# Four slots of 32 tokens to a gather, and weighted sums on four column strips, in a hybrid attention and expert layer

## The chip, the cores and the metric

The kernel runs on one core of one Trainium2 chip. Its five engines, TensorE (PE), VectorE (DVE), ScalarE (ACT), GpSimd (POOL) and SyncE (SP), each take their own instructions in order and wait for one another through semaphores; 16 DMA engines move data between HBM and the on-chip memory. The metric is the device time of one execution in microseconds; less is better.

## What is computed

One layer for 1024 prompt tokens and 32 sample tokens of width 1024, in fp32: a normalised input goes through one projection, then through a gated delta rule and a differential attention, then an output product, and last through PEER, a mixture of 16384 single-neuron experts. The change is in PEER. Each token has 8 heads, each picks 16 experts, so a token has 128 slots:

```python
eidx = jnp.take_along_axis(cand_i, pos, axis=-1)
gate = jax.nn.softmax(top_s, axis=-1)
u = jnp.take(u_tab, eidx, axis=0)
act = jax.nn.gelu(jnp.einsum('thkd,td->thk', u, xb).astype(F32), approximate=False)
coef = (gate * act).astype(xb.dtype)
vv = jnp.take(v_tab, eidx, axis=0)
return jnp.einsum('thk,thkd->td', coef, vv)
```

For each slot there are a row u and a row v of 1024 numbers; the token's output is the sum over its slots of gate x gelu(u . h2) x v, where h2 is the normalised row of the token.

## The kernel before

The tokens are nine tiles: eight of 128 prompt tokens, and the sample's 32 tokens. After some 710 us of other work begins the stream, in which everything is timed in slots. Number `t * 128 + n` is slot n of tile t; there are 1056 numbers, as the sample's 32 tokens are packed four slots to a number. For each number `c`:

- POOL gathers with one indirect DMA, into one of the `RING = 7` buffers of `uvbuf`, for each of the tile's 128 tokens the 8 KB row (u and v) that its index names (L2059). It waits for the buffer's last user, slot `c - 7`.
- DVE multiplies u with h2 and sums, a dot product of 128 x 1024 (L2230).
- ACT applies gelu (L2130), multiplies with the gate (L2132) and makes of the 128 factors a stationary for PE, a diagonal (L2139), one of `DIAGS = 4`.
- PE adds factor x v to the tile's sums in PSUM (L2193), `LAG = 3` slots later in its order than the other engines' work of the slot. The tile of 128 tokens by 1024 columns is four quadrants: 64 tokens, 512 columns each. In fp32 each product is two instructions.

In three stretches, given by the table `EVERY`, some slots are summed on DVE (L2216) and not on PE: three of four in the projection stage, one of four in the delta stage, one of three from the attention stage to slot 512. The DVE sums are added by PE at the tile's end (L2198). ACT then copies the sums out of PSUM (L2162), and a chain of small steps adds them to the residual, normalises and stores the tile. The sample's four groups of slots are added up at the very end by a matmul with a folding matrix (L2283).

Beside the slots run, woven in by their slot numbers, the other stages: the router of tiles 1 to 3 (slots 0 to 115), the projection (115 to 221), the delta rule (221 to 334) and the attention (334 to 477) of tiles 4 to 8, and then the router of tiles 4 to 8, one tile per 128 slots. Each engine has one order, in which a stage's step that is due at slot p stands behind the slots up to p, so a step that waits holds the slots behind it, too. A stage begins on every engine when SP has ended the stage before it. The router writes the indices (L1963) and the gates (L1970) of a tile; the first gather of a tile waits for its indices.

## Time and profile before

| | |
|---|---|
| median of 3 runs | 3946.1 us (3943.34 to 3946.84) |
| the profiled execution: span from its first to its last instruction | 3936.0 us |
| DVE busy in the span | 2461.3 us (63%) |
| PE busy | 2827.2 us (72%) |
| ACT busy | 1515.0 us (38%) |
| moved by DMA | 1303.86 MB, mean 331 GB/s |
| first dot product of slot 0, 115, 221, 334, 477, 512 | 723, 1078, 1446, 1828, 2364, 2511 us |

Of the profiled execution the page gives the span; the median of the runs is 10.1 us above it, the work that lies around the instructions. Busy time is a union over an engine's instructions. The chain of waits follows what ended last back through what released it, so its shares add up to the stretch it is asked for.

### The profile page before, as it was taken

Reading aid. Unit: us, or ns where it says so; the run is one execution under the profiler, and the core shown is the slowest. Engines: PE = TensorE matmul, PEld = TensorE weight load, DVE = VectorE, ACT = ScalarE, POOL = GpSimd, SP = SyncE. Lnnn points to the kernel's source line nnn. Section 1 sums busy time; section 2 is a strip of 40 time slices with the busy share of each in tenths; the row PEclk is TensorE's granted clock in tenths of the full one; section 3 lists DMA queues with packets and bytes.
Section 4 is the critical chain, followed back from the end, with each engine's and each line's share of the span. In section 5 each row is a group of like instructions: output and inputs, shape, how many; then the busy total and the mean of one; then the engine's idle time right before and its main releaser. Section 6 shows DMA issues by size and latency. Waiting matters only on the chain.

```text
span 3936.0 us, 44810 instructions
## 1 busy us (share of the span) xinstructions
PE 2827.2 (72%) x14811; PEld 1309.3 (33%) x14811; DVE 2461.3 (63%) x5383; ACT 1515.0 (38%) x4412; POOL 1202.4 (31%) x1160
## 2 busy tenths in 40 slices
PE   7989688378769876874577766487677667668665
PEld 2437444244245423551233334041132124114110
DVE  0336345479879557885777675756656756755664
ACT  2223232234347324543465442433443343343333
POOL 0003100233444323333322232333433333333342
PEclk9999799688789888996788887586677678668766
DMA  9233332899999799889987889899999999999997
GB/s 354 104 140 112 123 139 84 319 374 351 383 387 394 309 349 383 302 319 355 372 303 266 295 337 363 337 417 415 421 413 413 421 416 413 422 421 418 413 385 308
DMA packets 235103, 1303.86 MB, mean 331 GB/s; under 512 B 25862, under 2 KB 30238, under 8 KB 98683
## 3 DMA queue, kind: packets, MB, share of 16 engines
q0 software_dynamic: 156016, 1120.64, 71.1%
q1 hardware_dynamic: 75146, 170.27, 11.7%
q10 hardware_dynamic: 3712, 10.09, 0.7%
q8 instruction: 121, 1.98, 0.2%
q14 instruction: 108, 0.88, 0.1%
HBM read 1270.18 MB, written 35.05 MB: 332 GB/s over the span
## 4 chain that ended last, share of the span: by engine, by line
DMA 32%; PE 25%; DVE 13%; ACT 6%; issue 4%; POOL 1%; SPq 1%; another core or an unknown queue 0%; DVEq 0%; ACTq 0%; POOLq 0%
DMA uvbuf<-in_peer_uv,idx 26%; PE PS L2193 9%; DVE uvbuf L2230 6%; PE PS L1815 4%; PE PS L2550 4%; DMA uvbuf<-in_peer_uv,idx_s 2%; PE PS L1490 2%; DMA wq<-in_peer_wq 1%; DVE yacc L2216 1%; PE PS L2547 1%; PE PS L1801 1%; PE PS L1462 1%; DMA ckeys<-rest_scratch 1%; POOL uvbuf L2059 1%; ACT dots L2132 1%
## 5 line engine op out<-in xcount | busy, mean ns | idle before, releaser
L2059 POOL DMA_INDIRECT uvbuf<-in_peer_uv,idx x1024 | 1096.3, 1071 | 1988.2 <-PE PS L2193 1697.8
L2193 PE MATMUL PS<-uvbuf,diag 64*64 64x512 f32 x7240 | 1259.5, 792 | 488.6 <-ACT diag L2139 463.4
L2230 DVE SCALAR_TENSOR_TENSOR uvbuf<-uvbuf,PS 128x1024 f32<-128x1024 f32 x544 | 664.2, 1221 | 531.0 <-DMA uvbuf<-in_peer_uv,idx 475.4
L2230 DVE SCALAR_TENSOR_TENSOR uvbuf<-uvbuf,h2e 128x1024 f32<-128x1024 f32 x512 | 621.4, 1220 | 298.8 <-DMA uvbuf<-in_peer_uv,idx 297.6
L2130 ACT ACTIVATE dots<-dots 128x1 f32<-128x1 f32 x1056 | 213.5, 202 | 1509.9 <-DVE uvbuf L2230 1507.9
L2193 PEld LDWEIGHTS PS<-uvbuf,diag 64*64 64x64 f32 x7240 | 242.1, 161 | 1221.7 <-ACT diag L2139 1031.4
L1815 PEld LDWEIGHTS PS<-h2T,wq 128*128 128x128 f32 x2304 | 289.9, 200 | 211.8 <-issue 166.9
L1815 PE MATMUL PS<-h2T,wq 128*128 128x128 f32 x2304 | 328.5, 293 | 42.8 <-ACT h2T L1755 22.8
L2139 ACT ACTIVATE diag<-ident,dots 128x64 f32<-128x64 f32 x905 | 314.8, 348 | 49.0 <-PE PS L2193 19.6
L2132 ACT ACTIVATE dots<-dots,gate 128x1 f32<-128x1 f32 x1024 | 301.2, 294 | 33.3
L483 PE MATMUL PS<-w_in_sb,hT 128*128 128x512 f32 (+1 forms) x512 | 202.1, 553 | 3.7 <-DVE hT L508 2.7
L2216 DVE SCALAR_TENSOR_TENSOR yacc<-uvbuf,dots,yacc 128x1024 f32<-128x1024 f32 x147 | 188.5, 1282 | 0.1
L1490 PE MATMUL PS<-wout,mT 128*128 128x512 f32 x288 | 146.0, 642 | 27.8 <-ACT mT L1378 25.5
L2550 PE MATMUL PS<-wst,hT 128*128 128x512 f32 x320 | 143.2, 604 | 0.0
L1433 PE MATMUL PS<-KT,qrows 64*128 64x512 f32 (+4 forms) x240 | 79.3, 623 | 79.3 <-DVE sc L1534 39.5
L483 PEld LDWEIGHTS PS<-w_in_sb,hT 128*128 128x128 f32 x512 | 93.0, 192 | 110.9 <-issue 107.8
L2130 ACT ACT_TABLE_LOAD x82 | 105.2, 1283 | 40.3 <-DVE uvbuf L2230 38.9
L1801 PE MATMUL PS<-keysT,qhT 128*128 128x128 f32 x288 | 53.5, 344 | 70.8 <-ACT qhT L1760 70.8
L2547 PE MATMUL PS<-hT,wst 128*128 128x272 f32 x384 | 96.5, 405 | 0.0
L1490 PEld LDWEIGHTS PS<-wout,mT 128*128 128x128 f32 x288 | 53.9, 203 | 102.2 <-issue 77.8
L2550 PEld LDWEIGHTS PS<-wst,hT 128*128 128x128 f32 x320 | 60.6, 193 | 79.4 <-issue 79.4
L2547 PEld LDWEIGHTS PS<-hT,wst 128*128 128x128 f32 x384 | 72.7, 195 | 28.7 <-issue 13.8
(446 smaller groups left out, 3234.4 us busy)
## 6 DMA issues: line engine op xcount, KB each, us to landing
wq<-in_peer_wq SPq DMA_DIRECT2D x12, 2048.0 KB, 36.5
uvbuf<-in_peer_uv,idx POOLq DMA_INDIRECT x1024, 11.3
w_in_sb<-in_w_in SPq DMA_DIRECT2D x7, 2048.0 KB, 18.5
wst<-in_w_in SPq DMA_DIRECT2D x7, 2048.0 KB, 27.1
wada<-in_w_ada SPq DMA_DIRECT2D x5, 2048.0 KB, 14.6
wq<-in_w_ada SPq DMA_DIRECT2D x5, 2048.0 KB, 10.8
sh<-pre_scratch SPq DMA_DIRECT2D x12, 768.0 KB, 5.7
wout<-in_w_out SPq DMA_DIRECT2D x2, 4096.0 KB, 24.3
```

The lines of the kernel that those rows point to most:

```text
L483: last = pe.matmul(PS[:, n % 6, 0:w], hT[:, p, k, :], g["w_in"][:, k, c:c + w], start=(k == 0), stop=(k == DC - 1))
L1490: last = pe.matmul(PS[:, self.YB, :], mT[:, k, :], self.wout[:, k, c * 512:(c + 1) * 512], start=(k == 0), stop=(k == DC - 1))
L1815: last = pe.matmul(PS[:, self.QBANK[b % len(self.QBANK)], j * P:(j + 1) * P], self.weights(c, n), self.h2T[:, c, :], start=(c == 0), stop= ...
L2059: pool.indirect_dma_start(out=g["uvbuf"][:, c % RING, :], out_offset=None, in_=d["peer_uv"], in_offset=bass.IndirectOffsetOnAxis(ap=at, ax ...
L2130: act.activation(g["acts"][:, of], g["dots"][:, of], ACT.Gelu).then_inc(f["gelu"], 1)
L2132: act.activation(g["coef"][:, of], g["acts"][:, of], ACT.Copy, scale=by).then_inc(f["coef"], 1)
L2139: act.activation(g["diag"][:, at % DIAGS, :], g["ident2"][:, :], ACT.Copy, scale=g["coef"][:, of]).then_inc(f["diag"], 1)
L2193: last = pe.matmul(PS[out, r, :], g["diag"][tokens, (at - 1) % DIAGS, :], g["uvbuf"][tokens, c % RING, D + h * 512:D + (h + 1) * 512], sta ...
L2216: dve.scalar_tensor_tensor(g["yacc"][:, :], rows, by, g["yacc"][:, :], ALU.mult, ALU.add).then_inc(f["summed"], 1)
L2230: dve.scalar_tensor_tensor(g["uvbuf"][:, c % RING, 0:D], g["uvbuf"][:, c % RING, 0:D], 1.0, h2, ALU.mult, ALU.mult, accum_out=g["dots"][:, ...
L2547: last = pe.matmul(PS[:, b, 0:half], self.w[:, order % 2, j, i % 4 * P:(i % 4 + 1) * P], self.hT[:, j, x * half:(x + 1) * half], start=(j ...
L2550: last = pe.matmul(bank, self.hT[:, j, i * P:(i + 1) * P], self.w[:, order % 2, j, :], start=(j == 0), stop=(j == DC - 1))
```

## The change

A gather now brings, for 32 tokens, four slots each: partition 32q + p holds token p of a strip of 32, in slot 32q + c. A tile is four strips of 32 gathers. The number of gathers and their size stay.

- The stationary is 128 x 32: it folds the four groups of 32 partitions, so one product over all 128 partitions adds four slots of 32 tokens. PE makes four products, one for each 256 columns of v, into four strips of 32 partitions of one PSUM bank; two banks alternate from strip to strip. ACT copies the sums out after each strip (four copies of 32 x 256).
- All slots are summed on PE. L2216, the table `EVERY`, the quadrants and the last fold are gone.
- Indices and gates must be laid out by strips. The router writes them as before; SP stores the indices to HBM, waits, loads them back in four pieces, and then does the same with the gates (`pack`). The first gather of a tile waits until all of it has landed. In the router stages these DMAs stand in SP's order between its other loads.
- h2 of a strip is needed four times, on the four groups of partitions. For tiles 0 to 3 POOL loads it so, per strip, four loads of 32 rows. For the later tiles PE makes it with a folding matrix, two products per strip into one of two pairs of banks; ACT copies h2 of the tile into SBUF for it.
- The late router has one PSUM bank for its queries and one for its scores, where it had two and two.

```diff
-EVERY = ((PROJECT_AT, DELTA_AT, 4, (0, 1, 2)), (DELTA_AT, ATTEND_AT, 4, (0,)), (ATTEND_AT, NSLOT * FRONT, 3, (0,)))
-QUARTERS = [(r, h, slice(64 * r, 64 * r + 64), slice(64 * ((r + h) % 2), 64 * ((r + h) % 2) + 64)) for h in range(2) for r in range(2)]
+STRIP = 32
+STRIPS = [(j, slice(STRIP * j, STRIP * j + STRIP), slice(256 * j, 256 * j + 256)) for j in range(4)]
...
+    def pack(self, sp, rt):
+
+        g, r = self.g, self.r
+        if rt >= HELD:
+            sp.wait_ge(self.experts.f["coef"], number(rt - HELD + 1, 0))
+        some(sp, r["packed"], 128 * rt)
         sp.wait_ge(r["idx_ready"], rt + 1)
+        sp.dma_start(g["idx_scratch"][rt], g["idx"][:, rt % RAW, :]).then_inc(r["idx_out"], 16)
+        sp.wait_ge(r["idx_out"], 16 * (rt + 1))
+        self.packed(sp, rt, g["idx_by_strip"], g["idx_scratch"])
         sp.wait_ge(r["gate_ready"], rt + 1)
+        sp.dma_start(g["gate_scratch"][rt], g["gate"][:, rt % RAW, :]).then_inc(r["gate_out"], 16)
+        sp.wait_ge(r["gate_out"], 16 * (rt + 1))
+        self.packed(sp, rt, g["gate_by_strip"], g["gate_scratch"])
+
+    def packed(self, sp, rt, to, scratch):
+
+        of = SLOTS[rt] // STRIP
+        for q, tokens, _ in STRIPS:
+            rows = scratch[rt, 0:of * STRIP, q * STRIP:(q + 1) * STRIP].rearrange("(s p) c -> p s c", p=STRIP)
+            sp.dma_start(to[tokens, rt % HELD, 0:of * STRIP].rearrange("p (s c) -> p s c", s=of), rows).then_inc(self.r["packed"], 16)
...
         sp.wait_ge(r["stored"], 16 * kept_rows(rt))
-        sp.wait_ge(r["idx_ready"], rt + 1)
-        sp.wait_ge(r["gate_ready"], rt + 1)
+        sp.wait_ge(r["packed"], 128 * (rt + 1))
...
+        def strip_rows(u):
+
+            t, n = divmod(u, 4)
             pool.wait_ge(r["stored"], 16 * kept_rows(t))
+            some(pool, f["dotted"], STRIP * (u - 1))
+            for _, tokens, _ in STRIPS:
+                pool.dma_start(g["h2e"][tokens, u % 2, :], g["h2_scratch"][t, n * STRIP:(n + 1) * STRIP]).then_inc(self.h2_in[u % 2], 16)
 
         def gather(c):
             t, n = (NT, c - number(NT, 0)) if c >= number(NT, 0) else divmod(c, NSLOT)
-            if n == 0 and group(t):
-                pool.wait_ge(f["packed"], 16 * 8)
-            elif n == 0:
-                pool.wait_ge(r["idx_ready"], t + 1)
+            if n == 0:
+                pool.wait_ge(r["packed"], 128 * (t + 1))
+            some(pool, f["v_used"], c - RING + 1)
...
+        def weighted(n):
+            c = number(t, n)
+            pe.wait_ge(f["diag"], c + 1)
+            pe.wait_ge(self.uv_in[c % RING], 16 * (c // RING + 1))
+            if n % STRIP == 0:
+                some(pe, f["taken"], c // STRIP - 1)
+            for j, strip, cols in STRIPS:
+                last = pe.matmul(PS[strip, c // STRIP % 2, 0:256], g["diag"][:, c % DIAGS, :], g["uvbuf"][:, c % RING, D + cols.start:D + cols.stop],
+                                 start=(n % STRIP == 0), stop=(n % STRIP == STRIP - 1))
+            last.then_inc(f["v_used"], 1)
```

Three places in the engines' orders. First PE near the end of the projection stage, before; `L2528` and `L2550` are the projection's products, `L2193` is a weighted sum.

```order
L2528 MATMUL PS<-wab,hT 128x8 x16
L2193 MATMUL PS<-uvbuf,diag 64x512 x4
L2528 MATMUL PS<-wab,hT 128x8 x24
L2550 MATMUL PS<-wst,hT 128x512 x10
L2193 MATMUL PS<-uvbuf,diag 64x512 x4
L2550 MATMUL PS<-wst,hT 128x512 x16
```

The same place now, where the projection's lines are `L2481` and `L2503`, and `L2170` is a weighted sum.

```order
L2481 MATMUL PS<-wab,hT 128x8 x16
L2170 MATMUL PS<-uvbuf,diag 32x256 x4
L2481 MATMUL PS<-wab,hT 128x8 x24
L2170 MATMUL PS<-uvbuf,diag 32x256 x4
L2503 MATMUL PS<-wst,hT 128x512 x2
L2170 MATMUL PS<-uvbuf,diag 32x256 x4
L2503 MATMUL PS<-wst,hT 128x512 x4
```

A sum stands behind every four products of the projection, where it stood behind every sixteen.

Then SP's order at the end of the first router stage, before: the last store of h2, then the projection stage's loads (`taps_rows` and those below it).

```order
L1716 DMA h_scratch<-h2r 128x1024
L2361 DMA taps_rows<-pre_scratch 36x128
L2362 DMA taps_rows<-in_state_conv 36x128
L2363 DMA taps_rows<-in_conv_w 48x128
L2365 DMA rows_kept<-in_x_prompt 128x1024 x4
L2357 DMA wst<-in_w_in 128x8x512
L2368 DMA rows_kept<-in_x_sample 32x1024
```

Now the four moves of tile 3's indices and gates stand there, each a store and a load of four pieces.

```order
L1699 DMA idx_scratch<-idx 128x128
L1712 DMA idx_by_strip<-idx_scratch 32x4x32 x4
L1703 DMA gate_scratch<-gate 128x128
L1712 DMA gate_by_strip<-gate_scratch 32x4x32 x4
L2314 DMA taps_rows<-pre_scratch 36x128
L2315 DMA taps_rows<-in_state_conv 36x128
L2316 DMA taps_rows<-in_conv_w 48x128
L2318 DMA rows_kept<-in_x_prompt 128x1024 x4
L2310 DMA wst<-in_w_in 128x8x512
```

The projection's first loads moved behind them, and behind the wait at the router stage's end for all of them.

Last DVE in the attention stage of tile 5, before; `L2230` is a slot's dot product, `L2216` a slot's sum, the others belong to the softmax.

```order
L2264 RECIPROCAL sse<-sse 128x1
L2230 SCALAR_TENSOR_TENSOR uvbuf,dots<-uvbuf,h2e 128x1024 x2
L2216 SCALAR_TENSOR_TENSOR yacc<-uvbuf,dots,yacc 128x1024
L1554 RECIPROCAL inv<-ls 128x2
L1557 TENSOR_SCALAR mixc<-inv,ls,nlam 128x1
L1560 SCALAR_TENSOR_TENSOR sc<-sc,mixc 128x896
L1534 TENSOR_SCALAR sc<-PS,cfar 128x512
L2230 SCALAR_TENSOR_TENSOR uvbuf,dots<-uvbuf,h2e 128x1024
```

The same place now; `L2207` is the dot product.

```order
L2225 RECIPROCAL sse<-sse 128x1
L2207 SCALAR_TENSOR_TENSOR uvbuf,dots<-uvbuf,h2e 128x1024 x2
L1548 RECIPROCAL inv<-ls 128x2
L1551 TENSOR_SCALAR mixc<-inv,ls,nlam 128x1
L1554 SCALAR_TENSOR_TENSOR sc<-sc,mixc 128x896
L1528 TENSOR_SCALAR sc<-PS,cfar 128x512
L2207 SCALAR_TENSOR_TENSOR uvbuf,dots<-uvbuf,h2e 128x1024
```

The sum is gone, and the rest kept its order.

## Rows read from the trace of the kernel before

**Rows 1.** of the page: GB/s in 40 slices of 98.4 us
```profile
GB/s 354 104 140 112 123 139 84 319 374 351 383 387 394 309 349 383 302 319 355 372 303 266 295 337 363 337 417 415 421 413 413 421 416 413 422 421 418 413 385 308
```

**Rows 2.** stretches: us, busy (instructions) of PE PEld DVE ACT POOL, clock, DMA, GB/s
```profile
723.00:1078.00 355.00, 263.04 (x1806) 140.25 (x1808) 275.94 (x886) 136.89 (x401) 134.85 (x113) 0.81 0.96 378
...
1078.00:1446.00 368.00, 315.87 (x1198) 174.31 (x1190) 266.52 (x399) 167.31 (x529) 130.51 (x108) 0.89 0.92 359
...
1446.00:1828.00 382.00, 259.02 (x1776) 158.95 (x1776) 285.89 (x530) 173.22 (x471) 137.27 (x120) 0.86 0.89 340
...
1828.00:2364.00 536.00, 359.06 (x1692) 161.00 (x1692) 370.40 (x602) 263.07 (x679) 164.49 (x146) 0.79 0.84 318
...
2511.00:3827.00 1316.00, 931.05 (x5296) 306.24 (x5288) 824.73 (x1921) 514.25 (x1652) 502.88 (x533) 0.74 1.01 415
```

**Rows 3.** timeline of PE, projection stage: start, us, engine, line, operation, shapes, count
```profile
1341.19 14.00 PE L2550 MATMUL PS<-wst,hT 128*128 128x512 f32 x32
1355.12 1.09 PE L2193 MATMUL PS<-uvbuf,diag 64*64 64x512 f32 x8
1356.14 14.00 PE L2550 MATMUL PS<-wst,hT 128*128 128x512 f32 x32
```

**Rows 4.** the chain that ended last, by line, of 1320 to 1440 us
```profile
by line: PE PS L2550 86.6%; PE PS L2528 7.6%; PE PS L2193 5.9%
```

**Rows 5.** L2193 alone from 1130 to 1446 us, columns as in group 2
```profile
1130.00:1446.00 316.00, 35.55 (x248) 6.64 (x248) 0.94 0.91 355
```

**Rows 6.** the chain by line: 723:1078, 1078:1446, 1446:1828, 1828:2364, 723:2511, in this order
```profile
by line: DMA uvbuf<-in_peer_uv,idx 35.1%; PE PS L1815 16.2%; PE PS L2193 14.7%; DVE uvbuf L2230 10.3%; PE PS L1801 3.4%; DVE scr L1953 2.5%; DVE scr L1957 2.5%; issue 2.3%; another core or an unknown queue 2.3%; DVE ef L1960 1.9%; DVE ti L1
...
by line: PE PS L2550 38.5%; PE PS L2547 11.3%; PE PS L2193 7.1%; DMA uvbuf<-in_peer_uv,idx 6.8%; DVE uvbuf L2230 5.7%; PE PS L2528 4.7%; DVE yacc L2216 4.6%; issue 4.4%; ACT L2130 2.1%; DVE hT L2593 2.1%; DVE accT L2611 1.8%; ACT L2471 1.0%
...
by line: DMA uvbuf<-in_peer_uv,idx 15.2%; issue 9.2%; DVE uvbuf L2230 8.3%; PE PS L2193 5.7%; PE PS L2910 5.6%; PE PS L2911 5.2%; PE PS L2897 4.2%; DVE lb L3051 3.6%; DMA onorm<-in_gdn_onorm 3.4%; DVE U L3068 3.3%; DMA out_new_gdn_s<-S 3.1%
...
by line: DMA uvbuf<-in_peer_uv,idx 13.3%; PE PS L1490 12.1%; issue 11.2%; PE PS L1462 6.6%; DMA ckeys<-rest_scratch 6.4%; PE PS L2193 6.3%; DVE uvbuf L2230 6.3%; PE PS L1433 4.7%; DMA ckeys<-in_cache_k 4.7%; ACT sc L1340 4.1%; DVE sc L1534 
...
by line: DMA uvbuf<-in_peer_uv,idx 15.0%; PE PS L2550 7.9%; DVE uvbuf L2230 7.8%; PE PS L2193 7.6%; issue 7.0%; PE PS L1490 3.6%; PE PS L1815 3.5%; DMA wq<-in_peer_wq 2.7%; DVE yacc L2216 2.5%; PE PS L2547 2.3%; PE PS L1462 2.0%; DMA ckeys<
```

**Rows 7.** timeline, all engines, five places; in brackets: idle time and its releaser
```profile
1074.65 0.29 DVE L1970 TENSOR_TENSOR gate<-gate,gs 128x128 f32<-128x128 f32 x1
...
1076.28 1.84 SPq L2365 DMA_DIRECT2D rows_kept<-in_x_prompt  x4
...
2503.22 0.29 DVE L1963 SCALAR_TENSOR_TENSOR idx<-ef 128x128 uint32<-128x128 f32 x1
...
2503.78 0.94 POOL L2059 DMA_INDIRECT uvbuf<-in_peer_uv,idx  x1 [11.12 <-DVE idx L1963]
...
2800.60 0.29 DVE L1963 SCALAR_TENSOR_TENSOR idx<-ef 128x128 uint32<-128x128 f32 x1
...
2824.15 0.94 POOL L2059 DMA_INDIRECT uvbuf<-in_peer_uv,idx  x1 [2.59 <-PE PS L2193]
...
3821.29 1.00 POOL L2059 DMA_INDIRECT uvbuf<-in_peer_uv,idx_s  x1 [10.82 <-DMA gate_s<-gate]
...
3915.53 3.78 PE L2283 MATMUL PS<-h2e,fold 128*128 128x512 f32 x4 [2.99 <-DVE h2e L2248]
```

**Rows 8.** DMA issues: count, KB each, median us to landing; 1078:1446, 2511:3827 (two), 3920:3936
```profile
wst<-in_w_in SPq DMA_DIRECT2D x7, 2048.0 KB, 27.1
...
uvbuf<-in_peer_uv,idx POOLq DMA_INDIRECT x508, 12.8
...
h2r<-x_scratch SPq DMA_DIRECT2D x4, 512.0 KB, 7.8
...
out_y_s<-ye POOLq DMA_DIRECT2D x1, 128.0 KB, 2.2
```

**Rows 9.** groups of the page: count, busy us, mean ns, idle us before
```profile
L2139 ACT ACTIVATE diag<-ident,dots 128x64 f32<-128x64 f32 x905 | 314.8, 348 | 49.0 <-PE PS L2193 19.6
...
L2216 DVE SCALAR_TENSOR_TENSOR yacc<-uvbuf,dots,yacc 128x1024 f32<-128x1024 f32 x147 | 188.5, 1282 | 0.1
```

More of the change, by code:

```diff
@@ L1130, in number @@
     return t * NSLOT + n
-def on_dve(c):
-    return 3 * LAG < c % NSLOT < NSLOT - 1 and any(a <= c < b and c % few in some for a, b, few, some in EVERY)
 class Attention:
@@ L2090, in pool @@
         slots = Between(gather, number(NT, SLOTS[NT]))
-        weave(slots, tiles(), finish())
+        weave(slots, rows(), finish())
         slots.rest()
@@ L2103, in row @@
         for k, (t, lo, hi) in enumerate(self.steps):
-            slot, flush, more = turn(k)
-            emits += [(slot, n, flush if n == hi - lo - 1 else None) for n in range(hi - lo)]
+            slot, more = turn(k)
+            emits += [(slot, n) for n in range(hi - lo)]
             woven += [shifted(x, at) for x in more]
@@ L2109, in emit @@
         def emit(n):
-            slot, n, flush = emits[n]
+            slot, n = emits[n]
             slot(n)
-            if flush:
-                flush()
-        slots = Between(emit, at, lag, [number(t, 0) for t in range(1, NTILES)] if lag else ())
+        slots = Between(emit, at, lag)
         weave(slots, *woven)
@@ L2122, in scalar, with slot @@
         f, g, fi = self.f, self.g, k - 1
-        SK = g["PS"][:, :, :].rearrange("p b c -> p (b c)")
-        def diagonal(n):
-            c = number(t, lo + n)
-            of = slice(lo + n, lo + n + 1)
-            by = g["gate_s"][:, of] if group(t) else g["gate"][:, t % HELD, of]
+        def slot(n):
+            c = number(t, n)
+            of = slice(n, n + 1)
+            if n == 0:
+                act.wait_ge(self.r["packed"], 128 * (t + 1))
             act.wait_ge(f["dotted"], c + 1)
@@ L2157, in finish @@
[L2157 to L2164 removed]
+            act.activation(g["coef"][:, of], g["acts"][:, of], ACT.Copy, scale=g["gate_by_strip"][:, t % HELD, of]).then_inc(f["coef"], 1)
```

256 lines of the change are left out of this document (99 added, 157 removed).

## The prediction

> **What bounds the kernel now.** I read the bytes moved per slice first, then the engines by stage, then the chain of waits of each stage. The program has three parts. Up to about 710 us little is gathered. From slot 0 (723 us) to slot 512 (2511 us) the gathers run beside other stages, in slices that move 266 to 394 GB/s. From slot 512 on it is 413 to 422, down to the last two slices [rows 1]: there the DMA engines are busy all the time (1.01) while PE, DVE and ACT are not [rows 2], so 512 slots take 1316 us, 2.57 each, and no cheaper arithmetic can shorten that part. A gain must come from slots 0 to 511, which take 1788/512 = 3.5 us each.
>
> In those the stages differ. The slots 161 to 219, the last part of the projection stage, are bound by PE: its rows alternate 32 projection matmuls (14.0 us) and one weighted sum (1.02 us from its start to the next projection row), without a gap [rows 3], and the chain there is PE alone [rows 4]. The router stage (slots 0 to 115) is bound by DMA and DVE in turn (0.96 of the DMA, DVE 276 of 355 us) [rows 2]. In the delta and attention stages (slots 221 to 477) no engine is full; the chain passes between PE, DVE, ACT and the gathers, and sums on DVE (L2216) and PE (L2193) are small parts of it [rows 6].
>
> **The price of one weighted sum on PE.** A sum is 8 instructions of 512 columns today, in four quadrants. One instruction of 512 columns takes 14.00/32 = 0.44 us alone [rows 3]; eight in a row would be 3.5 us, but they take 1.02: four run side by side, in two rounds of 0.51, of which 0.43 is streaming and 0.08 overhead. The new form has four strips of 32 columns of the array and 256 columns of data each: two rounds of 0.22 + 0.08, or 0.60 us, if the strips also run side by side. No row shows strips that share all 128 rows of the array. The bounds are 0.60 and 8 x 0.30 = 2.4 (one after another); with two at a time it is 1.0. I take 0.60, since the row it is nearest to has two quadrants reading the same partitions at once.
>
> The Trainium skill, "TensorE: Matmul & The Clock Gate", Part 3 (Measured speedup vs the span model), tells of three column tiles that ran 2.38 times as fast as one by one. By that, my estimate is that four strips take 1.35 of one, 0.76 us a slot, and the time below would be some 15 us higher; the quadrants of [rows 3], 3.4 times as fast as one by one, are in between.
>
> **Part by part**, in us against the profiled span of 3936.0.
>
> Projection: +20. Of the 91 slots 130 to 220 PE now sums 31 (248/8) [rows 5]; the others are on DVE. 91 x 0.60 - 31 x 1.02 = +23, in a stretch where PE is the chain from 1230 us on (60 slots: +21). DVE gets 68 sums less, but it is not late there; where it is (1130 to 1230) that may give some back. Bounds +10 and +25.
>
> Router stage: -10. L2193 is 14.7% of 355 us of chain, 52 us [rows 6]; 0.60 for 1.02 would take 21 from it. No DVE sum stood there, and DVE and DMA come next. Bounds -21 and 0.
>
> Delta, attention and the last router (1446 to 2511): -32. L2216 is 2.5% of 1788 us of chain, 44.7, of which the projection stage has 4.6% of 368 = 16.9; 27.8 are left [rows 6]. L2193 is 21.8 and 33.8 us of chain in delta and attention. PE's sums there go from 88 to 113 and from 100 to 143, so its time goes from 90 to 68 and from 102 to 86 us: -5 and -5. Together -38; I keep -32, as parallel paths are close behind. Bounds -75 and 0. Cover for the added ACT work (one more diagonal of 0.35 us [rows 9] in every third or fourth slot, four copies each 32 slots): ACT is below half busy there [rows 2].
>
> The detour of indices and gates: +30. Each tile's indices now go to HBM and back, then its gates, on SP's queue: four trips, each waited for. A trip takes 2.2 us with idle DMA and 7.8 (for 512 KB) in the full stretch [rows 8]. So 11 us with the issues (four times 2.2; a load's issue takes 0.46 [rows 7], mostly beside another's landing), or 31 under load. Three places pay. Before slot 0 nothing else runs and SP holds the block's end: +9. Before the projection stage SP now ends the router stage 31 us after the last index, so its loads, issued at 1076 just after the last gate (1074.65) [rows 7], start 28 us late; DVE's and PE's first steps of that stage wait for them, with the dots and sums of the following slots queued behind, and the ring of 7 gathers (17 us) covers part: +10 (0 to 28). Before slot 512 the gather waits for the index already, and issues 0.3 us after it [rows 7]; the DMA is drained, so the unloaded trips count in full: +11 (6 to 22).
>
> The same in the full stretch: +6. The index is there at 2800.9, its gather goes out at 2824.15 [rows 7], 23 us later; 31 is 8 too late. A gather lands 12.8 us after issue and needs 2.5 alone [rows 8], so some 10 us of queued gathers cover that. I take 0.8 us for each of four tiles, and 3 us for the added bytes (five times 0.26 MB).
>
> Strips of h2: +4. 16 strips of 512 KB for 4 tiles are 6 MB more, 14 us of DMA at 417 GB/s, most of it where the DMA is not full. POOL's 60 more issues lie in its waits.
>
> Ends: -12. The packing by POOL ahead of the last tile, 10.8 us of wait [rows 7] in which the queue ran dry, is gone: -7. So is the fold at the very end, a matmul of 3.78 us behind copies [rows 7]; smaller copies stay: -5. The single PSUM bank of the router and the h2 matmuls lie in PE's idle time.
>
> Sum: +20 - 10 - 32 + 30 + 6 + 4 - 12 = +6. Span 3942. The median lies 10.1 us above the span, so **3952 us**: within 0.2% (8 us), which is about what a measurement of this kernel can tell from no change.
>
> **Rivals.**
> Faster, *DVE's sums held the whole loop*. In delta and attention every stage step stands behind dots and sums on DVE, and the freed 101 us (79 sums of 1.28 [rows 9]) could come off at nearly a half, not at 28%: with the router's whole 21 and L2193 alike that is -75 and -20, so 3952 - 43 - 10 = 3899. For it: no engine is full there. Against: the chain has L2216 at under a twentieth of any stage [rows 6].
>
> Slower, *the detour is longer than its cover*. Its loads are pieces of 128 bytes, four times as many pieces as rows, on a queue that shares 16 engines with 8 KB rows. A 2 MB load of 2 KB pieces takes 27.1 us [rows 8], an eighth of it 3.4; the eight strip loads at that rate cost 27 us, with two stores at 7.8 and a last landing of 2.2 some 45. The steady tiles pay from 33 us on (23 plus 10 of cover), once for each of four: 12 x 4 = 48, and the projection 14 more, less the 3 counted: 4011.
>
> The Trainium skill, "DMA: Bandwidth & Descriptors", Queues, rings and completion order, says that each DMA engine goes round its queues, one packet of several pieces from each. By that each of the four loads of a trip waits for a packet of gathers, which speaks for this rival; the 7.8 us of a load that moves in 1.2 alone agrees.
>
> Slower, *the change does not do what it says*: the strips run in pairs. Then a slot costs 1.02, the projection +61, PE's other gains vanish: 3952 + 41 + 20 = 4013; one after another, PE would be the bound everywhere, above 4200. For it: no row shows this form. Against: the quadrants.
>
> **Chances.** Forecast 0.47 (own range 3925 to 3985), faster rival 0.24, detour 0.16, strips 0.13. Of the forecast's 0.47 I put 0.11 below 3938 and 0.19 above 3954. So faster 0.35, same 0.17, slower 0.48. From 3875 to 4030 is left out half of the strips' case, a quarter of the faster rival and a little of the detour: 0.17.
>
> **What would show it.** A weighted sum of about 0.6 us on PE at full clock; 32 projection matmuls with four sums between them in 16.2 us, no longer 15.0; slot 512's gather some 11 us behind its index, and the projection's loads some 28 us behind the last gate; no drop of the rate at later tiles; attention's slots 0.1 us shorter (16 us over 143 slots). The prediction is wrong if a sum takes 1 us or more, if attention falls by more than 40 us, or if the rate dips at slots 640, 768 and 896.

## The result, and the profile after

The changed kernel takes 3966.5 us (median of 4 runs, 3961.9 to 3975.5), the kernel before 3945.3 beside it. The ratio is 1.0056, with a 95% interval of 1.0042 to 1.0070: slower by some 22 us. Forecast were 3952.0 us and a range of 3875 to 4030.

The profiled execution has a span of 3964.8 us and took 3967.1 in all. So only 2.3 us lie around the instructions, and 1.7 in later runs of the kernel before; its profiled execution, 10 us under its median, was one of its quicker ones (later runs of that kernel lie between 3934 and 3963). The spans differ by 28.8 us, the medians by 21.2. Stages are compared below by one execution each, in which a stage scatters by some 6 us where nothing in it was changed.

GB/s in 40 slices, of the page of the changed kernel (answers to [rows 1]):

```profile
GB/s 352 103 141 108 128 133 82 296 370 373 388 361 400 287 312 388 332 334 342 389 299 279 300 317 383 301 418 421 401 412 421 421 395 421 421 408 420 421 420 332
```

Stretches of the changed kernel, cut at the same slots as in [rows 2] (slot 0, 115, 221, 334, 477, 512, 1024): length, busy us and instructions of PE, PEld, DVE, ACT and POOL, granted clock, DMA share, GB/s:

```profile
733.00:1089.00 356.00, 214.86 (x1812) 140.10 (x1816) 276.20 (x888) 138.50 (x414) 139.84 (x129) 0.74 0.99 381
1089.00:1485.00 396.00, 348.70 (x1750) 179.84 (x1742) 185.53 (x327) 187.40 (x606) 127.16 (x121) 0.88 0.91 340
1485.00:1864.00 379.00, 238.25 (x1968) 164.89 (x1968) 256.41 (x502) 182.49 (x508) 143.78 (x135) 0.80 0.93 352
1864.00:2400.00 536.00, 344.12 (x2028) 167.92 (x2028) 320.13 (x560) 275.72 (x733) 169.43 (x160) 0.76 0.85 318
2549.00:3864.00 1315.00, 711.32 (x5340) 290.28 (x5344) 825.43 (x1920) 516.38 (x1700) 501.46 (x522) 0.61 1.01 416
```

The full stretch is as before, 415 and 416 GB/s with the DMA full. In the full stretch three slices of the page stand out, 401, 395 and 408 where the neighbours have 412 to 421: there the gathers of slots 640, 768 and 896 go out late. PE has less to do everywhere but in the projection, and the granted clock (a mean of stretches at 1.2 and at 2.4 GHz, as a share of the latter) fell, from 0.81 to 0.74 in the router stage and from 0.74 to 0.61 in the full stretch. The router, delta and attention stages (first, third and fourth row) are as long as they were: 356, 379 and 536 us, where [rows 2] have 355, 382 and 536. The projection stage alone changed, from 368 to 396.

Timeline of PE in the projection stage (start, length, engine, line, operation, count), beside [rows 3]; L2170 is a weighted sum, L2503 the projection:

```profile
1381.73 0.64 PE L2170 MATMUL PS<-uvbuf,diag 128*32 128x256 f32 x8
1382.30 3.70 PE L2503 MATMUL PS<-wst,hT 128*128 128x512 f32 x8
1385.93 0.64 PE L2170 MATMUL PS<-uvbuf,diag 128*32 128x256 f32 x8
1386.50 3.70 PE L2503 MATMUL PS<-wst,hT 128*128 128x512 f32 x8
```

Eight projection products and a sum come every 4.20 us (1381.73 to 1385.93). Eight products alone are 3.5 us (14.00/32 x 8, [rows 3]), so a sum costs 0.57 us from its start to the next product and 0.13 more ahead of it: 0.70.

The chain that ended last, by line, in the projection, delta and attention stages (answers to [rows 6]):

```profile
by line: PE PS L2503 37.2%; PE PS L2500 20.6%; PE PS L2170 11.8%; DMA uvbuf<-in_peer_uv,idx_by_strip 8.0%; PE PS L2481 4.4%; DMA gate_scratch<-gate 3.7%; DMA idx_scratch<-idx 1.7%; DVE uvbuf L2207 1.5%; PE PS L2516 1.3%; DVE hT L2546 1.3%; 
...
by line: DMA uvbuf<-in_peer_uv,idx_by_strip 17.2%; DVE uvbuf L2207 8.1%; issue 7.4%; PE PS L2863 5.7%; PE PS L2864 5.5%; DMA out_new_gdn_s<-S 5.2%; DVE lb L3004 3.9%; DVE U L3021 3.8%; PE PS L2850 3.6%; DMA onorm<-in_gdn_onorm 3.5%; PE PS L
...
by line: PE PS L1484 13.9%; DMA uvbuf<-in_peer_uv,idx_by_strip 10.8%; issue 10.3%; PE PS L1456 8.5%; PE PS L1427 6.8%; DMA ckeys<-rest_scratch 5.5%; ACT sc L1334 5.3%; PE PS L2170 4.8%; DMA ckeys<-in_cache_k 4.5%; DVE uvbuf L2207 4.3%; POOL
```

In delta and attention the sums (L2170) are down to 4.8% of 536 us, 26 us, and below 3.5% of 379 in delta, 13 us; what they gave up went to the gathers in delta (17.2% of 379, 65 us, for 58 before) and to the stage's own products in attention (L1484 and L1456: 120 us, for 100 before).

Timeline of the changed kernel at three tile starts (answers to [rows 7]): the last gate of tile 3 and the projection's first loads, the index and first gather of tile 4 (slot 512), and of tile 5 (slot 640):

```profile
1085.15 0.29 DVE L2001 TENSOR_TENSOR gate<-gate,gs 128x128 f32<-128x128 f32 x1
...
1107.02 1.73 SPq L1712 DMA_DIRECT2D gate_by_strip<-gate_scratch  x4
...
1111.34 1.84 SPq L2318 DMA_DIRECT2D rows_kept<-in_x_prompt  x4
...
2533.92 0.29 DVE L1994 SCALAR_TENSOR_TENSOR idx<-ef 128x128 uint32<-128x128 f32 x1
...
2542.78 0.94 POOL L2057 DMA_INDIRECT uvbuf<-in_peer_uv,idx_by_strip  x1 [28.92 <-DMA gate_by_strip<-gate_scratch]
...
2837.08 0.29 DVE L1994 SCALAR_TENSOR_TENSOR idx<-ef 128x128 uint32<-128x128 f32 x1
...
2837.46 0.34 SPq L1699 DMA_DIRECT2D idx_scratch<-idx  x1
...
2844.18 1.74 SPq L1712 DMA_DIRECT2D idx_by_strip<-idx_scratch  x4
...
2845.97 0.43 SPq L1703 DMA_DIRECT2D gate_scratch<-gate  x1
...
2862.82 1.73 SPq L1712 DMA_DIRECT2D gate_by_strip<-gate_scratch  x4
...
2872.93 0.94 POOL L2057 DMA_INDIRECT uvbuf<-in_peer_uv,idx_by_strip  x1 [14.40 <-PE PS L2170]
```

The projection's `rows_kept` loads go out 26 us behind the last gate (1111.34 - 1085.44), where it was 1.3. Slot 512's gather goes out 8.6 us behind the end of its index, where it was 0.3. Slot 640's goes out 35.6 us behind, where it was 23.3; of these, 17 us are the wait for the store of the gates (2845.97 to 2862.82).

Against the terms of the prediction, by the first dot product of a slot in both executions, us:

| stretch | predicted | measured |
|---|---|---|
| up to slot 0 | +9 | +9.8 |
| router stage (0 to 115) | -10 | +0.7 |
| projection (115 to 221) | +30 | +28.3 |
| 221 to 512 (-32, and +11 ahead of slot 512) | -21 | -0.6 |
| 512 to 1024 (+6 and -7) | -1 | -0.9 |
| 1024 to the end | -5 | -8.5 |
| strips of h2, spread over 0 to 512 | +4 | in the rows above |
| sum | +6 | +28.8 |

What is missing lies in two rows, router and 221 to 512: 31 us, of which some 8 may be the quick execution of before. Either the gains weren't there, or something took them back.

### The profile page after: what moved, and what is told of

Its sections match the earlier page's. It is cut to its first block, busy times and chain, and to the rows that moved or that the text cites. A ratio compares the mean times of both kernels' runs of the same rounds, so it can differ in the third digit from the quotient of the medians.

```text
span 3964.8 us, 47730 instructions
## 1 busy us (share of the span) xinstructions
PE 2534.2 (64%) x16051; PEld 1310.0 (33%) x16051; DVE 2284.0 (58%) x5227; ACT 1565.4 (39%) x4661; POOL 1212.3 (31%) x1208
## 4 chain that ended last, share of the span: by engine, by line
DMA 35%; PE 24%; DVE 11%; ACT 6%; issue 4%; POOL 1%; SPq 1%; another core or an unknown queue 0%; DVEq 0%; ACTq 0%; POOLq 0%
DMA uvbuf<-in_peer_uv,idx_by_strip 30%; PE PS L2170 6%; DVE uvbuf L2207 5%; PE PS L1844 4%; PE PS L2503 4%; PE PS L2500 2%; PE PS L1484 2%; POOL uvbuf L2057 1%; PE PS L1456 1%; DMA wq<-in_peer_wq 1%; ACT dots L2128 1%; PE PS L1427 1%; DMA gate_scratch<-gate 1%; DMA ckeys<-rest_scratch 1%; ACT diag L2133 1%
## 5 line engine op out<-in xcount | busy, mean ns | idle before, releaser
L2057 POOL DMA_INDIRECT uvbuf<-in_peer_uv,idx_by_strip x1056 | 1113.0, 1054 | 2059.0 <-PE PS L2170 1921.5
L2170 PE MATMUL PS<-uvbuf,diag 128*32 128x256 f32 x8448 | 886.8, 517 | 780.2 <-ACT diag L2133 777.7
L2207 DVE SCALAR_TENSOR_TENSOR uvbuf<-uvbuf,PS 128x1024 f32<-128x1024 f32 x544 | 664.2, 1221 | 537.5 <-DMA uvbuf<-in_peer_uv,idx_by_strip 535.0
L2207 DVE SCALAR_TENSOR_TENSOR uvbuf<-uvbuf,h2e 128x1024 f32<-128x1024 f32 x512 | 620.7, 1221 | 419.5 <-DMA uvbuf<-in_peer_uv,idx_by_strip 418.6
L2170 PEld LDWEIGHTS PS<-uvbuf,diag 128*32 128x32 f32 x8448 | 210.1, 127 | 1337.3 <-ACT diag L2133 1170.7
L1844 PE MATMUL PS<-h2T,wq 128*128 128x128 f32 x2304 | 349.3, 305 | 115.9 <-ACT qhT L1789 72.7
L2133 ACT ACTIVATE diag<-fold,dots 128x32 f32<-128x32 f32 x1056 | 339.5, 321 | 173.1 <-PE PS L2170 140.3
L1844 PEld LDWEIGHTS PS<-h2T,wq 128*128 128x128 f32 x2304 | 308.4, 211 | 211.6 <-issue 91.2
L2128 ACT ACTIVATE dots<-dots,gate_by_strip 128x1 f32<-128x1 f32 x1056 | 310.6, 294 | 34.3
L1484 PE MATMUL PS<-wout,mT 128*128 128x512 f32 x288 | 148.9, 650 | 30.5 <-ACT mT L1372 29.0
L2503 PE MATMUL PS<-wst,hT 128*128 128x512 f32 x320 | 150.3, 611 | 0.0
L1484 PEld LDWEIGHTS PS<-wout,mT 128*128 128x128 f32 x288 | 54.2, 206 | 99.9 <-issue 73.4
L1456 PE MATMUL PS<-V,aT 128*128 128x128 f32 x360 | 68.4, 346 | 24.3 <-issue 10.9
L2503 PEld LDWEIGHTS PS<-wst,hT 128*128 128x128 f32 x320 | 57.7, 191 | 73.8 <-issue 73.8
L421 ACT ACTIVATE stage<-PS 128x512 f32<-128x512 f32 (+1 forms) x32 | 17.4, 544 | 160.3 <-PE PS L483 159.8
```

Source lines behind the costliest of these rows:

```text
L1484: last = pe.matmul(PS[:, self.YB, :], mT[:, k, :], self.wout[:, k, c * 512:(c + 1) * 512], start=(k == 0), stop=(k == DC - 1))
L1844: last = pe.matmul(PS[:, self.QBANK[b % len(self.QBANK)], j * P:(j + 1) * P], self.weights(c, n), self.h2T[:, c, :], start=(c == 0), stop= ...
L2057: pool.indirect_dma_start(out=g["uvbuf"][:, c % RING, :], out_offset=None, in_=d["peer_uv"], in_offset=bass.IndirectOffsetOnAxis(ap=idx[:, ...
L2128: act.activation(g["coef"][:, of], g["acts"][:, of], ACT.Copy, scale=g["gate_by_strip"][:, t % HELD, of]).then_inc(f["coef"], 1)
L2133: act.activation(g["diag"][:, c % DIAGS, :], g["fold"][:, 0:STRIP], ACT.Copy, scale=g["coef"][:, of]).then_inc(f["diag"], 1)
L2170: last = pe.matmul(PS[strip, c // STRIP % 2, 0:256], g["diag"][:, c % DIAGS, :], g["uvbuf"][:, c % RING, D + cols.start:D + cols.stop], st ...
```

## The experiments

Ratios are to the kernel before, run on the same chip, with 95% intervals; the changed kernel's is 1.0056. A thousandth is 3.9 us.

**Is a DVE sum worth its share of the chain?** The kernel before, DVE sums from slot 221 on cut to 8 columns:

```diff
-                dve.scalar_tensor_tensor(g["yacc"][:, :], rows, by, g["yacc"][:, :], ALU.mult, ALU.add).then_inc(f["summed"], 1)
+                w = 8 if c >= DELTA_AT else D
+                dve.scalar_tensor_tensor(g["yacc"][:, 0:w], rows[:, 0:w], by, g["yacc"][:, 0:w], ALU.mult, ALU.add).then_inc(f["summed"], 1)
```

> The kernel before, with DVE's weighted sums from slot 221 on cut from 1024 to 8 columns (left out: the other 1016 columns of those sums; their waits stay). It frees about 79 x 1.2 = 95 us of DVE time in slots 221 to 511. Theory 1 (the prediction's): the chain's share of L2216 is what they are worth, so slots 221 to 512 get some 28 us shorter and the whole 3917. Theory 2: in these stages other work of the same length runs beside the sums (gathers, PE, the stage's own steps), so no more than 5 us come off, 3940 to 3945.

Measured: 0.9950 (0.9932 to 0.9967), 3931.3 us, -20 (-13 to -27). Between the two theories and nearer to the first: the chain's 28 us were a little too much, and "covered by other work", at most 5 us, lies outside the interval.

**What is a cheaper sum on PE worth?** The kernel before with half the columns in each quadrant:

```diff
+            w = 512 if n == 0 else 256
...
-                last = pe.matmul(PS[out, r, :], g["diag"][tokens, (at - 1) % DIAGS, :], g["uvbuf"][tokens, c % RING, D + h * 512:D + (h + 1) * 512],
+                last = pe.matmul(PS[out, r, 0:w], g["diag"][tokens, (at - 1) % DIAGS, :], g["uvbuf"][tokens, c % RING, D + h * 512:D + h * 512 + w],
```

> The kernel before with 256 and not 512 columns in each quadrant product of a weighted sum (left out: half of each sum's columns). A sum on PE falls from 1.02 to some 0.57 us at full clock, about the new form's price, and nothing else changes. Theory 1 (a sum's share of the chain is its price): router stage -20, projection -14, delta -9, attention -14, full stretch 0: 3890. Theory 2 (only the stage bound by PE gains): projection -14, the others within 4 each: 3931. The prediction had -10, -14, -5 and -5 for the same cut.

Measured: 0.9926 (0.9903 to 0.9950), 3916.6 us, -29 (-20 to -38). Timeline of PE in its projection stage; L2194 is the sum, L2551 the projection:

```profile
1339.97 0.66 PE L2194 MATMUL PS<-uvbuf,diag 64*64 64x256 f32 x8
1340.56 14.00 PE L2551 MATMUL PS<-wst,hT 128*128 128x512 f32 x32
1354.49 0.66 PE L2194 MATMUL PS<-uvbuf,diag 64*64 64x256 f32 x8
```

A sum costs 0.59 us to the next product, 1340.56 less 1339.97, as foreseen. The total is what the prediction gave for that cut (-34), not the -57 of the full shares nor the -14 of the projection alone. By stages: router 347.4 us, projection 357.5, attention 531.5, where before had 355.1, 368.0 and 536.6; delta, with 382.0 for 381.3, shows no gain.

So both gains exist in the kernel before. Something in the changed kernel takes them back.

**How does a sum's price depend on the strips?** The changed kernel with one product of four (columns 256 to 1023 of the sum are left out):

```diff
-            for j, strip, cols in STRIPS:
+            for j, strip, cols in STRIPS[0:1]:
```

> The changed kernel with one of the four products of each weighted sum (left out: columns 256 to 1023 of the sum; the copies after a strip copy the first strip four times). A sum costs PE about 0.3 to 0.35 us and not 0.70 in the projection stage. Theory 1 (a sum's place in the chain is its price): projection stage -30 us, and about -12 each in the router and attention stages, -6 in delta; total about 3905. Theory 2 (only the projection stage is bound by PE, the others hide it): projection -30 and all other stages within 4 us; total about 3936.

Measured: 1.0023 (1.0012 to 1.0035), 3957.4 us. Timeline of PE, projection stage:

```profile
1380.82 0.62 PE L2170 MATMUL PS<-uvbuf,diag 128*32 128x256 f32 x2
1381.37 3.70 PE L2503 MATMUL PS<-wst,hT 128*128 128x512 f32 x8
1385.00 0.62 PE L2170 MATMUL PS<-uvbuf,diag 128*32 128x256 f32 x2
```

My expectation of 0.30 to 0.35 us was wrong. Two instructions in place of eight take 0.55 us (1381.37 less 1380.82), four strips 0.57; the projection stage stays as long, 397.3 us. So three more strips cost 0.02 us, and the run says nothing on what a cheaper sum would bring. It still gained 13 us on the changed kernel by the ratios, and in the profiles 12 in the router stage (344.1 us for 355.8), where it moved 393 GB/s for 381 and PE was as busy (214 us for 215); why is open.

**Are the loads of h2's strips what took the gains?** The changed kernel with these rows loaded once per tile (strips 1 to 3 use the rows of strip 0):

```diff
-            for u in range(1, 4 * FRONT):
+            for u in range(4, 4 * FRONT, 4):
                 yield STRIP * u - 16
                 strip_rows(u)
...
-                h2 = g["h2e"][:, u % 2, :]
+                h2 = g["h2e"][:, t % 2, :]
```

> The changed kernel with the rows of h2 loaded once per tile for tiles 0 to 3, four loads and not sixteen (left out: strips 1 to 3 of those tiles use the rows of strip 0). That is 12 x 0.52 = 6.3 MB less, 15 us of DMA at 417 GB/s, and 48 issues of POOL fewer. Theory A (the prediction's): it matters only where the DMA is full, about -4 us, nearly all of it in the router stage (slots 0 to 115). Theory B (these loads are what took back the gain of the sums): -12 to -15 us, spread over slots 0 to 511.

Measured: 0.9970 (0.9959 to 0.9981), 3934.5 us; -34 against the changed kernel, more than theory B's -15. By stages: router 348.3, delta 371.5, attention 528.0, 477 to 512 146.7. The gains of the router stage and of 221 to 512 are back: -6.8 and -18.3 against before.

**Is it the bytes, or their place?** The changed kernel with the same loads on ACT's queue at the same slots:

```diff
-            for _, tokens, _ in STRIPS:
-                pool.dma_start(g["h2e"][tokens, u % 2, :], g["h2_scratch"][t, n * STRIP:(n + 1) * STRIP]).then_inc(self.h2_in[u % 2], 16)
...
+                for _, tokens, _ in STRIPS:
+                    act.dma_start(g["h2e"][tokens, u % 2, :], g["h2_scratch"][t, n * STRIP:(n + 1) * STRIP]).then_inc(self.h2_in[u % 2], 16)
```

> The changed kernel with the loads of h2's strips (tiles 0 to 3) issued by ACT on its own queue at the same slots, and not by POOL in front of the gathers. Twelve of these sixteen loads cost 30 us in the run that left them out, 2.5 each, where 0.52 MB are 1.25 us at the full stretch's rate. Theory A (the place in POOL's queue is the price: four issues of 0.5 us on POOL, and the gathers stand behind the loads): -15 to -25 us, mostly in the router stage and in attention. Theory B (the transfer itself is the price, whichever queue brings it): within 5 us.

Measured: 0.9985 (0.9974 to 0.9997), 3942.2 us; -28 against the changed kernel, with every byte still moved. Stretches of its delta and attention stages:

```profile
1472.00:1839.00 367.00, 230.08 (x1968) 159.06 (x1968) 255.59 (x502) 182.25 (x508) 136.03 (x118) 0.83 0.95 362
1839.00:2372.00 533.00, 345.40 (x2028) 168.74 (x2028) 320.03 (x560) 275.12 (x733) 160.78 (x145) 0.76 0.85 321
```

They take 367 and 533 us, for 379 and 536. Cut at the same slots as the changed kernel, the run is 5.5 us earlier at slot 0, and shorter by 2.7 in the router stage, 5.4 in the projection, 11.3 in delta, 3.2 in attention and 1.7 each from 477 to 512 and 512 to 1024. So the place is the price and the bytes are a small part.

The place can be seen at slot 432, in attention. POOL and DVE in the changed kernel: a strip's four loads, the gather behind them, and the dot product that uses it (in brackets the idle time before and its releaser):

```profile
2219.99 2.04 POOL L2050 DMA_DIRECT2D h2e<-h_scratch  x4
2222.33 1.00 POOL L2057 DMA_INDIRECT uvbuf<-in_peer_uv,idx_by_strip  x1 [0.30 <-issue]
...
2235.91 1.23 DVE L2207 SCALAR_TENSOR_TENSOR uvbuf<-uvbuf,h2e 128x1024 f32<-128x1024 f32 x1 [5.32 <-DMA uvbuf<-in_peer_uv,idx_by_strip]
```

The same gather and dot product with the loads on ACT's queue:

```profile
2199.66 0.94 POOL L2049 DMA_INDIRECT uvbuf<-in_peer_uv,idx_by_strip  x1 [0.57 <-PE PS L2167]
...
2210.58 1.23 DVE L2204 SCALAR_TENSOR_TENSOR uvbuf<-uvbuf,h2e 128x1024 f32<-128x1024 f32 x1 [2.01 <-DMA uvbuf<-in_peer_uv,idx_by_strip]
```

From the gather's issue to its dot product are 13.58 us, and 10.92 without the loads ahead of it. Over the 15 such places (slots 16, 48 and so on to 464) the gather behind the loads lands 12.4 us after its issue in the changed kernel (median of those whose landing is known) and 9.5 here, and its dot product starts 4.5 us after the one before it on the mean, 3.3 here: 15 x 1.2 = 18 us, besides the 5.5 at slot 0. The rest of the 28 is not traced to a place.

Is it POOL's time, 64 issues of 0.53 us, or the queue? The same run with POOL issuing as often again from slot 16 on, for 2 KB each:

```diff
+                for _, tokens, _ in STRIPS:
+                    pool.dma_start(g["h2x"][tokens, :], g["h2_scratch"][t, n * STRIP:(n + 1) * STRIP, 0:16]).then_inc(self.x_out, 16)
```

> The run with h2's strips on ACT's queue, and again sixty loads of POOL at the places where the changed kernel has its loads of strips, four each, now of 32 rows x 64 bytes that nobody reads. POOL issues as often as in the changed kernel, but no 0.5 MB stands in the gathers' queue. Theory A (POOL's time for the issues, 2.1 us per strip, is what moving the loads won): back to the changed kernel, 3960 to 3967. Theory B (the 0.5 MB in the same queue ahead of the gathers): stays within 6 of the run without them, 3942 to 3948.

Measured: 0.9984 (0.9971 to 0.9997), 3943.3 us: theory B. POOL's operations on these tiles in it and in the changed kernel (count, shortest, median and longest ns):

```profile
L2062 POOL DMA_DIRECT2D h2x<-h_scratch x60: 496/550/683, 769.0 to 2330.8; - x60
```

```profile
L2050 POOL DMA_DIRECT2D h2e<-h_scratch x64: 489/527/608, 716.7 to 2347.2; - x64
```

POOL spends 33 us on the 60 issues and 34 on the 64 of the changed kernel, and the dot product behind them starts 3.4 us after the one before it. What costs is half a megabyte in the gathers' queue, ahead of them. Only at slot 0, where this run has no such issues, are the two not told apart.

**The same loads in the kernel before** (twelve, which nothing reads):

```diff
+                yield 32 * u - 16
...
+                for q in range(4):
+                    pool.dma_start(g["h2e"][q * 32:(q + 1) * 32, (t + 1) % 2, :], g["h2_scratch"][t, n * 32:(n + 1) * 32]).then_inc(self.x_out, 16)
```

> The kernel before with twelve more loads on POOL's queue, as in the changed kernel: for tiles 0 to 3 at slots 16, 48 and 80 of the tile four loads of the same 32 rows of h2, into the half of h2e that is idle then. Nothing reads them. Theory A (the loads alone cost what they cost in the changed kernel): +25 to +30 us, all of it between slots 16 and 464. Theory B (they cost that only beside the changed kernel's other work; here DVE and PE hold these stages): +10 or less.

Measured: 1.0026 (1.0016 to 1.0037), 3959.9 us, +10 (+6 to +15): nearer to theory B. There the loads cost a third of what they cost in the changed kernel. The delay at their places is the same, though: at these 12 slots the dot product starts 4.7 us after the one before it, where the kernel before has 3.7, which is 12 us in all and about what the run lost; the changed kernel has 4.8 there, and 3.6 with the loads on ACT's queue. Why the changed kernel loses more than that stays open.

**The detour through HBM.** The changed kernel with a semaphore for the indices and one for the gates:

```diff
-        self.packed(sp, rt, g["idx_by_strip"], g["idx_scratch"])
+        self.packed(sp, rt, g["idx_by_strip"], g["idx_scratch"], r["packed"])
...
-        self.packed(sp, rt, g["gate_by_strip"], g["gate_scratch"])
+        self.packed(sp, rt, g["gate_by_strip"], g["gate_scratch"], r["gates_packed"])
...
-                pool.wait_ge(r["packed"], 128 * (t + 1))
+                pool.wait_ge(r["packed"], 64 * (t + 1))
...
-                act.wait_ge(self.r["packed"], 128 * (t + 1))
+                act.wait_ge(self.r["gates_packed"], 64 * (t + 1))
```

> The changed kernel with one semaphore for the indices and one for the gates: a tile's first gather waits for the indices alone, ACT for the gates. Theory A (the detour through HBM is what delays the tile starts): the gather of slots 640, 768 and 896 goes out some 15 to 19 us behind its index and not 36, as early as in the kernel before, so the steps of +3.8 us per tile vanish; slot 512 starts some 3.5 us earlier, slot 0 some 4; total -18 to -23 us, 3944 to 3949. Theory B (the queue in front of a tile holds enough gathers, and the steps come from the added bytes): within 4 us of the changed kernel.

Measured: 1.0017 (1.0005 to 1.0029), 3951.5 us, -15 against the changed kernel. Its timeline at tile 5:

```profile
2825.67 0.29 DVE L1996 SCALAR_TENSOR_TENSOR idx<-ef 128x128 uint32<-128x128 f32 x1
...
2832.70 1.74 SPq L1713 DMA_DIRECT2D idx_by_strip<-idx_scratch  x4
...
2849.29 0.94 POOL L2059 DMA_INDIRECT uvbuf<-in_peer_uv,idx_by_strip  x1 [2.21 <-PE PS L2172]
```

Slot 640's gather goes out 23.3 us behind the end of its index (2849.29 - 2825.96), as in the kernel before, where the changed kernel had 35.6. Slots 512 to 1024 take 1309.9 us, for 1315.1; 477 to 512 143.0, for 149.4. Theory A, a little smaller than I said. Its delta stage is 6.5 us shorter too, though nothing changed there: that is the scatter.

With tile 3's detour behind the projection's first loads as well:

```diff
-        if behind:
-            self.pack(sp, rt)
...
             sp.dma_start(self.xt[0:LS, n - 1, :], d["x_sample"][0]).then_inc(self.x_in[n - 1], 16)
+            self.experts.first.pack(sp, FRONT - 1)
             yield self.at(0, 1)
```

> The run with indices ahead of the gates, and in it the detour of tile 3 moved on SP behind the projection's first loads (tile 3 is not gathered before slot 384). Theory A (the prediction's: SP's late loads hold the projection's start for some 10 us): the projection's first loads go out 2 to 4 us behind the last gate and not 26, slots 115 to 161 take 8 to 12 us less, total 3940. Theory B (the ring covers the delay, or the stage is held by PE later anyway): within 4 us of that run, 3951.

Measured: 1.0013 (1.0000 to 1.0027), 3953.5 us: no difference to the run before it, with some 7 us either way. Slots 115 to 130 did fall from 59.4 to 50.6 us, to what the kernel before has (51.0); at slot 300 both profiles stand at 1737.9 us. The delay is real where it arises, but it seems that what lies behind takes it up; by which path wasn't found.

**Both corrections:** indices ahead of the gates and h2's strips on ACT's queue, the edits of the two runs above in one kernel:

```diff
-                pool.wait_ge(r["packed"], 128 * (t + 1))
+                pool.wait_ge(r["packed"], 64 * (t + 1))
...
+                    act.dma_start(g["h2e"][tokens, u % 2, :], g["h2_scratch"][t, n * STRIP:(n + 1) * STRIP]).then_inc(self.h2_in[u % 2], 16)
```

> Both corrections in one kernel: indices ahead of the gates (ratio 1.0017 to the kernel before, where the changed kernel has 1.0056) and h2's strips on ACT's queue (0.9985). If the two costs lie in different places they add: 1.0056 - 0.0039 - 0.0071 = 0.9946, or 3926 against 3947. If one hides behind the other: 0.9985, 3941.

Measured: 0.9968 (0.9958 to 0.9978), 3936.8 us, -35 against the changed kernel where the sum of the two is -43. They add for the most part, and the result is faster than the kernel before, though the projection stage still takes 394 us.

**The projection stage.** DVE sums three of four slots again, into the u half of the slot's own buffer; PE adds the group of three with `fold`. This run and the next start from the one with both corrections:

```diff
+            if summed and c % 4 < 2:
+                return
...
-            last.then_inc(f["v_used"], 1)
+            last.then_inc(f["v_used"], 3 if summed else 1)
```

> The run with both corrections, and in the projection stage (slots 116 to 219) three of every four slots summed by DVE again, into the halves of the gather buffers whose u is used up, so that PE has two weighted sums for four slots and not four. A sum between projection products costs 0.70 us, and 26 groups of four save two each: 52 x 0.70 = 36 us if PE is the bound from slot 116 on, some 27 if only from slot 144 on. The prediction's step (the projection stage lost 20 us by moving the sums to PE) expects the stage back at 368 to 372 us and the whole 3900. Against: DVE gets 78 sums of 1.25 us more, and PE then waits for them (three buffers come free at once); the stage at 385 or more, the whole 3915 to 3926.

Measured: 1.0048 (1.0032 to 1.0064), 3970.2 us: wrong, and slower by 33 us than without. Timeline of POOL, projection stage (in brackets the idle time before and its releaser):

```profile
1385.16 0.94 POOL L2062 DMA_INDIRECT uvbuf<-in_peer_uv,idx_by_strip  x1 [17.97 <-PE PS L2188]
1386.40 0.94 POOL L2062 DMA_INDIRECT uvbuf<-in_peer_uv,idx_by_strip  x1 [0.30 <-issue]
1387.65 0.94 POOL L2062 DMA_INDIRECT uvbuf<-in_peer_uv,idx_by_strip  x1 [0.31 <-issue]
```

POOL sat idle for 17.97 us on PE's sum, its longest such wait (10 us is usual), and then issued three gathers in a row: three of seven buffers come free at once. The stage took 423 us. So each DVE sum now goes into the next slot's u half, and frees its own buffer; ACT no longer makes a stationary for these slots, either:

```diff
+            rows, by, out = g["uvbuf"][:, c % RING, D:2 * D], g["coef"][:, n:n + 1], g["uvbuf"][:, (c + 1) % RING, 0:D]
...
+                if on_dve(x):
+                    pool.wait_ge(f["summed"], sums_to(x))
+                else:
+                    pool.wait_ge(f["v_used"], on_pe(x))
```

> The run with both corrections, and again DVE sums in slots 116 to 219, three of every four slots, but each sum now goes into the u half of the next slot's buffer, so that its own buffer comes free with the sum and not three at once behind PE; PE adds the group's sum right ahead of the fourth slot's own. Theory A (the three buffers held at once are what made the other form of this slow): gathers no longer go out in threes, the projection stage takes 366 to 376 us where the run without DVE sums has 394, and the whole is 3910 to 3920, a ratio of some 0.990 to 0.993 to the kernel before. Theory B (DVE's 78 sums delay the stage's own steps on DVE as much as PE gains): the stage at 385 or more, the whole at 3932 to 3945.

Measured: 0.9938 (0.9923 to 0.9953), 3923.3 us. Timeline of PE, projection stage; L2200 adds the group, L2202 is the fourth slot's sum, L2548 the projection:

```profile
1394.04 0.64 PE L2200 MATMUL PS<-uvbuf,fold 128*32 128x256 f32 x8
1394.50 0.61 PE L2202 MATMUL PS<-uvbuf,diag 128*32 128x256 f32 x8
1395.04 14.00 PE L2548 MATMUL PS<-wst,hT 128*128 128x512 f32 x32
1408.97 0.64 PE L2200 MATMUL PS<-uvbuf,fold 128*32 128x256 f32 x8
```

Two sums and 32 products come every 14.93 us, where [rows 3] have 14.95 with one sum. Slots 161 to 221 take 215.9 us, as in the kernel before (215.1), for 236.6 without DVE sums; the stage takes 376.4. Theory A for the stage (376 was the upper end of what was expected); the whole is 3 us above its 3910 to 3920. This version is faster than both kernels: -24 us against before, -47 against the changed one.

## Why the prediction was right or wrong

The time lies in the range, and the slower side, 0.48, was the likeliest of the three. The forecast was 14.5 us low, and that has one main cause. One of the prediction's three signs of being wrong came true: the rate dips at slots 640, 768 and 896 (401, 395 and 408 GB/s). The other two did not, as a sum takes 0.57 us and attention fell by 1 us; but it did not fall by the 16 that were to show the forecast, either.

**Wrong: "Strips of h2: +4".** The step took 6 MB at 417 GB/s, 14 us, and let most of it vanish "where the DMA is not full", with POOL's issues in its waits. POOL's issues do lie in its waits (3943.3 us with 60 of them given back). The rest was wrong: 28 us went when the loads left the gathers' queue (interval of the difference some 7 either way), 34 when three quarters of them went altogether. The mean DMA share of a stage, 0.84 to 0.92 in the later ones of [rows 2], says that other queues find room. It doesn't say that a load put ahead of the gathers in their own queue is free: the gather behind it lands later, 12.4 us after its issue for 9.5, and the dot product waits for it. A load was worth 28/16 = 1.8 to 34/12 = 2.8 us, more than the 1.3 that its half megabyte takes at the full stretch's rate. The Trainium skill, "DMA: Bandwidth & Descriptors", Two DMAs through the same engine are not ordered, says that within one queue of one engine descriptors start in the order in which they stand. By that a gather behind a load in its queue starts after it, and with the load on another queue it need not; the runs agree, 3966.5 against 3942.2 us.

**Wrong: 10.1 us around the span.** The changed kernel's profile shows 2.3. The 10 us were mostly the distance of one quick execution from the median. The forecast, span and median shifted alike, was not hurt by it, but the difference of spans, 28.8 us, overstates the change by about 8.

**Hidden by the strips: router -10, delta to slot 512 -32.** With the loads on ACT's queue these stretches are 2 us and 17 us shorter than before, with three quarters of them left out 7 and 18, where -10 and -21 (the detour counted in) were forecast. So the second is right for the most part, and of the router's 10 us 2 to 7 came. The split was off: DVE's sums gave 20 (13 to 27) where I took 28; PE's cheaper sums gave 29 (20 to 38) in the kernel before, the projection with them, for the 34 I took.

**Right: the price of a sum.** 0.57 us against 0.60; the 0.13 us ahead of it I had left out, so 32 products with four sums take 16.8 us and not 16.2. The rival of strips in pairs falls: one strip takes 0.55, four 0.57 (in pairs, four rounds of 0.30, it would have been 1.2; the 1.0 given for it was too low). The estimate of 0.76 us, from the 2.38 times that the Trainium skill, "TensorE: Matmul & The Clock Gate", Part 3 (Measured speedup vs the span model), tells of three column tiles, missed. The four strips are 3.9 times as fast as four sums of one strip (4 x 0.55 / 0.57), and 3.1 times as fast as eight instructions of 0.22 in a row, the way the quadrants' 3.4 was counted. The same section's span model adds about 4 ns per tile; by it my estimate is 0.55 + 2 x 3 x 0.004 = 0.57, and there the trace agrees.

**Right in size, in part by luck: the projection, +20 and +10.** Slots 115 to 130 took 9.0 us more, 130 to 221 19.4: 130 to 161 gave 3.0 back, and 161 to 221, where PE is the chain, took 22.3 more, for the +21 of the working. With the 0.70 us that a sum costs there the same working gives 60 x 0.70 - 15 x 1.02 = +27. The 9 are the late loads (gone in the run that moved them); that they count in the end is not shown, since the whole didn't get faster.

**Right in size: the detour.** Start +9.8 for +9, of which 7.9 lie ahead of POOL's first DMA there (715.99 us, for 708.12) and the rest behind it, at the strip's four loads; slot 512's gather 8.6 us behind its index where I said some 11; in the full stretch 35.6 us where I said 31, and steps of +2.9, +3.7 and +3.9 at slots 640, 768 and 896 where I had 0.8 each with 3 for the bytes. The rival that prices the whole detour at 45 us per tile fell. Its reading of the queue was half right: a gate's store took 16.8 us under load, against the 7.8 I used for a trip.

**Undersized: the ends.** 1024 to the end gave 8.5 us for 5. Ahead of slot 1024, slots 896 to 1024 gave 11.4 us back against the kernel before, for 7. That 512 to 1024 came out at -0.9 for -1 is luck: the three steps, 10.5 us for the 6, and this gain cancel. The fold of [rows 7] is gone from the end.

**The faster rival** (DVE's sums held the whole loop, 3899) isn't borne out: it took nearly half of the 101 us that the DVE sums took, and cutting them to 8 columns gave 20 (13 to 27).
